# A two-layer hybrid decoder step: projection, LayerNorm and router logits in another order, and inverse roots by logarithm and exponential

### What is the reference?

```python
def _layernorm(x, g, b):
    xf = x.astype(jnp.float32)
    mu = xf.mean(-1, keepdims=True)
    var = jnp.square(xf - mu).mean(-1, keepdims=True)
    return ((xf - mu) * lax.rsqrt(var + LN_EPS) * g + b).astype(x.dtype)
...
    # end of the HGRN2 mixer, and of the retention mixer
    o = o * lax.rsqrt(jnp.mean(o * o, axis=-1, keepdims=True) + RMS_EPS) * norm_g
...
    o = (o - mu) * lax.rsqrt(var + GN_EPS)
...
        y_mix = jnp.einsum('bte,ed->btd', jnp.concatenate([ya, yb, yc], axis=-1), w_out[l])
        x = _layernorm(ALPHA * x + y_mix, ln1_g[l], ln1_b[l])
        x = _layernorm(ALPHA * x + _moe(x, router_w, router_b, ...), ln2_g[l], ln2_b[l])
...
    # in _moe; xt is (520, 1024), router_w (1024, 16)
    logits = (xt @ router_w + router_b).astype(jnp.float32)
    probs = jax.nn.softmax(logits, axis=-1)
    ...
```

### Which lines change?

The first half of the output projection (units 28 to 31, columns 0 to 511) stays as it was. Its last half (units 32 to 35, columns 512 to 1023) goes tile by tile, a bank for each tile; VectorE adds the residual, makes the statistics and normalises a tile as soon as its bank is whole, and TensorE puts the transposes and the logits of earlier tiles between the projections of later ones. Logits are made with tokens on partitions, so that nothing is turned back, and the bias is added by VectorE. ScalarE takes the root of one tile at a time. The first six splits of the experts are spread: two stand ahead of the logits, one after the shift, one after the gates, two after the routing. In the HGRN2 and retention mixers, square root on ScalarE and reciprocal on VectorE become Ln and Exp with scale -0.5 on ScalarE.

```diff
@@ -36,7 +36,7 @@
 MIX_UNITS = 2 * len(IN_PARTS) + 8
 PAIR_UNITS = 24
 PASS_UNITS = PAIRS * PAIR_UNITS
-QUAD_TURNS = 30
+QUAD_TURNS = 27
 
...
@@ -162,7 +159,7 @@
         ng = sb("ng", [P, 1])
         h0 = sb("h0", [P, 2, DEC_BATCH])
         rw = sb("rw", [P, KC, N_EXPERTS])
-        rb = sb("rb", [N_EXPERTS, 1])
+        rb = sb("rb", [P, N_EXPERTS])
         stats = sb("stats", [P, TILES, 24])
         mv = sb("mv", [P, TILES, 2])
...
@@ -466,7 +462,7 @@
             pool.dma_start(tab[:, P:TABLE_W], A["tables"][:, P:TABLE_W]).then_inc(s["tables_loaded"], 16)
             pool.dma_start(lev[:], A["levels"]).then_inc(s["tables_loaded"], 16)
             pool.dma_start(rw[:], A["router_w"].rearrange("(k p) e -> p k e", p=P)).then_inc(s["tables_loaded"], 16)
-            pool.dma_start(rb[:], A["router_b"].rearrange("(e o) -> e o", o=1)).then_inc(s["tables_loaded"], 16)
+            pool.dma_start(rb[:], A["router_b"].rearrange("(o e) -> o e", o=1).to_broadcast([P, N_EXPERTS])).then_inc(s["tables_loaded"], 16)
             for l in range(DEPTH):
...
@@ -742,57 +738,79 @@
                         op.then_inc(s[what], 1)
 
 
-                quads = []
-                for cc, half in W_OUT_ORDER:
-                    if half == 0:
-                        quads.append(turn())
-                    b = quads[cc]
-                    k0 = unit[0]
-                    unit_low(pe, l, k0)
-                    if cc == 0:
-                        pe.wait_ge(s["y_low"], l * 5 + (2, 5)[half])
+                def w_out_part(half, k0, tiles, place, first):
+
                     w = [mixer_split(k0, part).rearrange("p (k c) -> p k c", k=4) for part in range(2)]
-                    for t in range(TILES):
+                    for t in tiles:
                         r = rows_of(t)
                         for k in range(4):
                             for n, (a, bb) in enumerate(SPLIT3):
-                                op = nc.tensor.matmul(ps[0:r, b + t % 4, 256 * (t // 4):256 * (t // 4) + 256],
-                                                      ysT[:, bb, 4 * half + k, t * P:t * P + r], w[a][:, k, :],
-                                                      start=half + k + n == 0 and t < 4,
+                                op = nc.tensor.matmul(place(t, r), ysT[:, bb, 4 * half + k, t * P:t * P + r], w[a][:, k, :],
+                                                      start=half + k + n == 0 and first(t),
                                                       stop=half == 1 and k == 3 and n == 2, skip_group_check=True)
-                    op.then_inc(s["m_used"], 1)
+                    return op
+
+                quads = turn(), turn()
+                for cc, half in W_OUT_ORDER[:4]:
+                    b = quads[cc]
+                    unit_low(pe, l, unit[0])
+                    if cc == 0:
+                        pe.wait_ge(s["y_low"], l * 5 + (2, 5)[half])
+                    w_out_part(half, unit[0], range(TILES),
+                               lambda t, r: ps[0:r, b + t % 4, 256 * (t // 4):256 * (t // 4) + 256],
+                               lambda t: t < 4).then_inc(s["m_used"], 1)
                     unit[0] += 1
 
 
-                def logits(bank, th):
-
-                    for k in range(KC):
-                        op = nc.tensor.matmul(ps[0:N_EXPERTS, bank, 0:HALF], rw[:, k, :], x1T[:, k, th * HALF:(th + 1) * HALF],
-                                              start=k == 0, stop=k == KC - 1)
-                    op.then_inc(s["lgT_ps"], 1)
-
-                for t in range(TILES):
+                acc = turn()
+                turned = turn()
+                last_units = unit[0]
+
+                def w_out_tile(t):
+                    bank = acc + t if t < 4 else turned + 3
+                    for cc in range(2):
+                        for half in range(2):
+                            k0 = last_units + 2 * cc + half
+                            unit_low(pe, l, k0)
+                            op = w_out_part(half, k0, (t,), lambda t, r: ps[0:r, bank, 256 * cc:256 * cc + 256], lambda t: cc == 0)
+                            if t == 4:
+                                op.then_inc(s["m_used"], 1)
+                                unit[0] += 1
+                    if t < 4:
+                        op.then_inc(s["w_out_ps"], 1)
+
+                def turn_x1(t, b):
                     r = rows_of(t)
-                    pe.wait_ge(s["ln1_done"], l * TILES + NORM_ORDER.index(t) + 1)
-                    b = turn(apart=True)
+                    wait_apart(pe, s["ln1_done"], l * TILES + t + 1)
+                    pe.wait_ge(s["x1T_sb"], l * TILES + min(t, 3))
                     for k in range(KC):
                         op = nc.tensor.transpose(ps[:, b + k // 4, (k % 4) * P:(k % 4) * P + r],
                                                  x[0:r, t, k * P:(k + 1) * P], ident[0:r, 0:r])
                     op.then_inc(s["x1T_ps"], 1)
-                    if t == 3:
-
-                        pe.wait_ge(s["x1T_sb"], l * TILES + 3)
-                        logits(4 - b + 2, 0)
-                b = turn()
-                pe.wait_ge(s["x1T_sb"], (l + 1) * TILES)
-                logits(b, 1)
-                pe.wait_ge(s["lgT_sb"], l + 1)
-                b = turn(apart=True)
-                for t in range(TILES):
+
+                def logits(t):
                     r = rows_of(t)
-                    op = nc.tensor.transpose(ps[0:r, b, t * N_EXPERTS:(t + 1) * N_EXPERTS], lgT[:, t * P:t * P + r],
-                                             ident[0:N_EXPERTS, 0:N_EXPERTS])
-                op.then_inc(s["lg_ps"], 1)
+                    pe.wait_ge(s["x1T_sb"], l * TILES + t + 1)
+                    for k in range(KC):
+                        op = nc.tensor.matmul(ps[0:r, turned + 2, t * N_EXPERTS:(t + 1) * N_EXPERTS], x1T[:, k, t * P:t * P + r],
+                                              rw[:, k, :], start=k == 0, stop=k == KC - 1, skip_group_check=True)
+                    return op
+
+                w_out_tile(0)
+                w_out_tile(1)
+                turn_x1(0, turned)
+                w_out_tile(2)
+                turn_x1(1, turned)
+                logits(0)
+                w_out_tile(3)
+                turn_x1(2, turned)
+                logits(1)
+                w_out_tile(4)
+                turn_x1(3, turned)
+                logits(2)
+                logits(3)
+                turn_x1(4, turn())
+                logits(4).then_inc(s["lg_ps"], 1)
 
                 b = turn()
                 pe.wait_ge(s["mask_ready"], l + 1)
@@ -1083,9 +1101,11 @@
                        .then_inc(s["hg_out"], 16)
                 b = turn()
                 act.wait_ge(s["ms_ps"], l + 1)
-                nc.scalar.activation(quad4(b_b), ps[:, b:b + 4, 0:HALF], ACT.Sqrt, bias=eps[:, 1:2])
+                nc.scalar.activation(quad4(b_b), ps[:, b:b + 4, 0:HALF], ACT.Ln, bias=eps[:, 1:2])
                 act.drain()
-                act.sem_inc(s["ms_sqrt"], 1)
+                nc.scalar.activation(b_b[:], b_b[:], ACT.Exp, scale=-0.5)
+                act.drain()
+                act.sem_inc(s["ms_root"], 1)
...
@@ -1151,10 +1171,11 @@
                         swap(src, c_swapped[1])
                     b = turn()
                     act.wait_ge(s["cvar_ps"], n2)
-                    nc.scalar.activation(quad4(c_sq[j]), ps[:, b:b + 4, 0:HALF], ACT.Sqrt, bias=eps[:, 2:3])
+                    nc.scalar.activation(quad4(c_sq[j]), ps[:, b:b + 4, 0:HALF], ACT.Ln, bias=eps[:, 2:3])
                     act.drain()
-                    act.sem_inc(s["cvar_sqrt"], 1)
                     act.sem_inc(quad_free[b // 4], 1)
+                    for h in range(2):
+                        nc.scalar.activation(c_sq[j][:, h], c_sq[j][:, h], ACT.Exp, scale=-0.5).then_inc(s["cvar_root"], 1)
 
                 for p in range(len(IN_PARTS) + 1, len(IN_PARTS) + 2):
                     mixer_highs(p)
@@ -1163,14 +1184,12 @@
                     nc.scalar.activation(ysT[:, 0, k, :], y32[:, k, :], ACT.Copy).then_inc(s["y_high"], 1)
                 for p in range(len(IN_PARTS) + 2, MIX_UNITS // 2):
                     mixer_highs(p)
-                turns[0] += 4
+                turns[0] += 3
                 act.wait_ge(s["y_low"], (l + 1) * 5)
                 act.wait_ge(s["cs_out"], (l + 1) * 128)
                 for n, nm in enumerate(("ln1_g", "ln1_b")):
                     act.dma_start(lngb1[:, n, :], A[nm][l:l + 1, :].to_broadcast([P, D_MODEL])).then_inc(s["ln_loaded"], 16)
 
-                act.wait_ge(s["mv_ready"], l * (TILES + 1) + 1)
-                nc.scalar.activation(lnrs[:, :, 0], mv[:, :, 1], ACT.Sqrt, bias=eps[:, 0:1]).then_inc(s["std_ready"], 1)
                 def high(n, k):
 
...
@@ -1181,30 +1200,39 @@
                     for k in range(k0, k1):
                         high(n, k)
 
-                for t in range(TILES):
+                def root(i, t):
+
```

(127 more changed lines are left out.)

### What did one profiled run look like?

The page is one execution under the profiler, slowest core; times in us unless marked ns, Lnnn a source line. Parts: engine busy times, 40 slices in busy tenths (PEclk is TensorE's granted clock), DMA queues, the critical chain, the costliest instruction groups (busy, mean ns, idle before and its releaser), DMA issues.

```text
span 1608.8 us, 23002 instructions
## 1 busy us (share of the span) xinstructions
PE 1311.2 (82%) x8114; PEld 1139.3 (71%) x8114; DVE 1035.3 (64%) x1322; ACT 785.7 (49%) x847; POOL 100.6 (6%) x108
## 2 busy tenths in 40 slices
PE   7969989898359999999079699898971899999970
PEld 6968878787248777777079688886960677777750
DVE  3576444544638888887745764453544688888858
ACT  3532213220348888886325322232212688888851
POOL 5000101000060000000200001010002000000011
PEclk8986879899669999999579778998985899999995
DMA  9531313114369999998402102232325699999933
GB/s 276 171 103 53 94 53 109 53 57 157 105 216 396 383 392 394 390 390 303 171 27 79 40 28 68 82 91 66 101 87 205 218 385 394 385 392 394 391 146 147
DMA packets 147707, 321.49 MB, mean 200 GB/s; under 512 B 20600, under 2 KB 83760, under 8 KB 147504
## 3 DMA queue, kind: packets, MB, share of 16 engines
q1 hardware_dynamic: 102288, 248.02, 42.3%
q10 hardware_dynamic: 38624, 53.30, 9.6%
q0 software_dynamic: 6720, 19.17, 3.6%
HBM read 278.16 MB, written 42.31 MB: 199 GB/s over the span
## 4 chain that ended last, share of the span: by engine, by line
PE 60%; DVE 15%; issue 10%; ACT 6%; DVEq 4%; DMA 2%; ACTq 2%; POOL 1%; POOLq 0%
PE ps L555 16%; PE ps L841 10%; PE ps L864 8%; PE ps L759 7%; PE ps L563 5%; DVE ws L1763 4%; ACT ws L1178 2%; PE ps L823 1%; DVEq L1888 1%; PE ps L703 1%; DVE ws_more L1763 1%; DVE x L1735 1%; PE ps L712 1%; POOL xd L483 1%; PE ps L611 1%
## 5 line engine op out<-in xcount | busy, mean ns | idle before, releaser
L841 PE MATMUL ps<-ws,XeT 128*128 128x512 f32 x1152 | 282.8, 401 | 0.8 <-DVE XeT L1898 0.8
L555 PE MATMUL ps<-xsT,ws 128*128 128x260 f32 x2112 | 267.1, 289 | 9.9 <-DVE ws L1356 3.9
L555 PEld LDWEIGHTS ps<-xsT,ws 128*128 128x128 f32 x2112 | 264.0, 195 | 12.7 <-issue 4.9
L841 PEld LDWEIGHTS ps<-ws,XeT 128*128 128x128 f32 x1152 | 216.9, 191 | 51.6 <-issue 1.2
L1763 DVE TENSOR_TENSOR ws<-raw,ws 128x1024 fp32r<-128x1024 f32 x128 | 152.2, 1222 | 27.0 <-ACT ws L1178 26.8
L1178 ACT ACTIVATE ws<-raw 128x1024 fp32r<-128x1024 f32 x128 | 129.0, 1054 | 20.5 <-PE ps L864 16.0
L1383 DVE TENSOR_TENSOR ws<-raw,ws 128x1024 fp32r<-128x1024 f32 x64 | 75.4, 1219 | 90.5 <-ACT ws L935 88.8
L759 PE MATMUL ps<-ws,xsT 128*128 128x256 f32 (+1 forms) x960 | 115.3, 283 | 0.0
L1763 DVE TENSOR_TENSOR ws<-raw_a,ws 128x1024 fp32r<-128x1024 f32 x96 | 112.0, 1220 | 4.9 <-ACT ws L1178 4.9
L759 PEld LDWEIGHTS ps<-ws,xsT 128*128 128x128 f32 (+1 forms) x960 | 109.4, 170 | 5.6
L1178 ACT ACTIVATE ws<-raw_a 128x1024 fp32r<-128x1024 f32 x96 | 98.6, 1057 | 15.9 <-PE ps L841 15.9
(11 more groups left out here) (352 smaller groups left out, 1833.2 us busy)
## 6 DMA issues: line engine op xcount, KB each, us to landing
raw<-in_exp_w_up SPq DMA_DIRECT2D x96, 512.0 KB, 8.7
raw<-in_exp_w_gate SPq DMA_DIRECT2D x64, 512.0 KB, 8.6
raw<-in_w_in SPq DMA_DIRECT2D x56, 512.0 KB, 5.1
raw_b<-in_exp_w_gate SPq DMA_DIRECT2D x48, 512.0 KB, 9.0
raw_a<-in_exp_w_down SPq DMA_DIRECT2D x48, 512.0 KB, 5.1
raw_b<-in_exp_w_down SPq DMA_DIRECT2D x48, 512.0 KB, 7.8
raw_a<-in_exp_w_up SPq DMA_DIRECT2D x32, 512.0 KB, 8.8
raw<-in_exp_w_down SPq DMA_DIRECT2D x32, 512.0 KB, 8.6
```

The lines of the kernel that those rows point to most:

```text
L555: op = nc.tensor.matmul(ps[:, b + 2 * c + th, 0:HALF], w[a][:, k, c * P:(c + 1) * P], xsT[:, bb, 4 * half + k, th * HALF:(th + 1) * HALF], ...
L841: op = nc.tensor.matmul(ps[:, 2 * e + m, :], XeT[:, bb, e, 2 * q + kk, :], w[a][:, kk, :], start=q + kk + i3 == 0, stop=q == 3 and kk == 1 ...
```

### What were the times without the change?

| what | value |
| --- | --- |
| time, median of 3 (lowest to highest) | 1617.06 us (1607.89 to 1621.13) |
| the profiled execution's own time | 1610.59 us |
| its span in the profile | 1608.8 us |
| PE, PEld, DVE, ACT busy | 1311.2, 1139.3, 1035.3, 785.7 us |
| granted TensorE clock, mean | 0.878 of full speed |
| by engine, the chain that ended last | PE 60%, DVE 15%, issue 10%, ACT 6%, DVEq 4% |

### Faster or slower?

Run time went down by 1.6%.

The changed kernel took 1588.45 us (median of 6; 1584.99 to 1600.14) against 1617.45 us, a ratio of 0.9842 with a 95% interval of 0.9817 to 0.9868: faster by 1.6%. VectorE is busy for 995.8 us where it had 1035.3, ScalarE for 801.3 where it had 785.7.

A forecast was written before the change was run, and what follows sets the result against it. Bound: one dependent chain from output projection to logits. 363.9 + 28.8 + 5.8 + 3.2 + 1 = 402.7, logits at about 410, 12 us earlier; net 10.7 us a layer, 21 us in all: 1595 us, range 1583 to 1608.

The forecast's parts named there:

- The chain of the region: Layer 0, output projection to logits: last tile's projection ends at 402.7 us, logits at about 410, 12 us earlier.
- The net gain forecast: From projection to logits: 12 us earlier, less about 1.3 us given back, net 10.7 us a layer.
- 1 us of waiting for the first tile: TensorE, last half of the projection: about 1 us added for waiting on the first tile.
- Transposes, mis-sized: TensorE, before the last tile ends: three transposes at 1.94 us, 5.8 us added.
- The sum: TensorE's time to the last tile's projection end: 363.9 + 28.8 + 5.8 + 3.2 + 1 = 402.7 us.
- TensorE mostly idle: Kernel before, layer 0: TensorE mostly idle in the 29.8 us from last projection matmul to logits on VectorE.
- The strongest way to end slower: TensorE waits on VectorE at every tile, about 5 us each; extra table loads; about 1635 us; chance of slower 0.04.
- 4.7 forecast: VectorE per tile: residual, statistics, centring and finish take about 4.7 us against TensorE's 5.8, so it keeps up.
- the 21 us of gain: Whole kernel: net 10.7 us a layer, 21 us in all.
- The splits: Six weight splits precede the logits copy; after the change two splits on VectorE (2.4 us) remain before the logits.
- 1.3 us given back: After the logits: one split between shift and sum, one beside the position counts, cost about 1.3 us.
- The roots: Mixers: reciprocals of 3.40 us each leave VectorE, ScalarE gains one pass and perhaps a table load; counted as nothing.

### Why was the prediction right?

The sign, the size and the cause hold: 1588.45 us against a forecast of 1595 (1583 to 1608). How closely the chain was met is in part luck, as the points below say. The main cause of the measured gain is that VectorE's LayerNorm now runs under the last half of the output projection instead of after it. With only that order put back (the last half unit by unit, LayerNorm behind it, all else as changed) the kernel took 1625.2 us, 1.0051 of the kernel before, and the logits came 17 us a layer later than in the changed kernel. That is more than the 12.8 and 13.1 us that the change had gained at the logits, in part because tile by tile VectorE has 22.9 us of work behind the projection where the kernel before had 17.3.

- **The chain of the region.** Counted from the end of the retention mixer, the forecast had the last tile's projection end after 67.8 us and the logits after 75.1; measured were 68.0 and 74.7 us in layer 0 (before: 87.5). The net gain forecast was 10.7 us a layer; the two traces show 9.6 and 9.2 us at the experts' first matmul. The end of the projection met its mark because terms that were off cancelled: the first half took 30.4 us with 3.0 us of waits, where about 29 were counted (4.4 more), the transposes took 3.2 us less, and 1 us of waiting for the first tile did not come.
- **Transposes, mis-sized.** The sum took 1.94 us for the eight of a tile, from rows in which TensorE had just stood. Between projection matmuls eight of them cost 0.88 us of the chain. For three tiles that is 3.2 us less on TensorE before the last tile ends. The granted clock was 0.98 in that stretch; with LayerNorm behind the projection it was 0.58. The prediction also called TensorE mostly idle between projection and logits in the kernel before: from 393 to 422 us it is busy for 15.7 of 29 us, with transposes and logits at a granted clock of 0.76, so there was more than idle time to win.
- **A term that the sum lacked: the clock.** Part of the overlap's worth is not hidden work of VectorE but TensorE's speed. In the kernel with LayerNorm behind the projection, matmuls that nobody reads, put in to keep TensorE from standing, brought the logits forward by 4.3 us a layer; the ratio went from 1.0051 (1.0026 to 1.0076) to 1.0021 (1.0001 to 1.0040), intervals that overlap. So of the 17 us at least about 4 are the clock, which still fell once in that kernel; the other 13 or so are put down to the hidden work, as the remainder.
- **Two waits that the sum lacked.** TensorE waits for a second PSUM quad before it needs one: 1.29 us ahead of the projection, 1.71 us in its middle. With each wait put where the first write stands both vanish, the logits come 4.4 and 3.7 us earlier, and the kernel took 1582.1 us (ratio 0.9801, 0.9761 to 0.9842; the time alone does not part it from the changed kernel). Of that gain 3.0 us are the waits and most of the rest is the first half of the projection, which ran slowly behind the first wait. The 1 us of waiting for the first tile, which the sum did have, was not there.
- **The strongest way to end slower** was that TensorE would wait for VectorE at every tile. It did not: VectorE needed 4.6 us for a tile (4.7 forecast), TensorE 5.7 to 5.8 us of matmuls alone. (Its price was mis-added: 5 us at five tiles in two layers is 50 us, which less the 21 us of gain gives about 1646 us and not 1635.)
- **The splits.** The forecast counted their leaving the path as part of the gain and 1.3 us given back. With all six splits ahead of the logits again the logits themselves came 4.9 and 3.4 us later, but the experts started only 0.5 us later on average and the time was 1593.1 us (ratio 0.9852). Late splits free their buffers late, two weight loads of 512 KB then run beside the scatter, and that lands after 9.4 us instead of 6.2. From the logits to the experts' first matmul 3.2 and 3.9 us of the gain were given back, not 1.3.
- **The roots.** They were counted as nothing. In the kernel before, with nothing else changed, they gave 0.9995 (0.9971 to 1.0018), although VectorE loses 40 us of busy time.

What stays open: the two traces show 19 us of gain in the changed regions, the medians of all runs show 29 and the interval 21 to 30. The profiled execution of the kernel before was 6.9 us below its median and that of the changed kernel 4.5 us above; between kernels whose mixers and experts differ in nothing or in the roots alone, the stretch between the regions took 665 to 674 us. That is enough to cover the rest, but no run shows that it is all of it. Nor has any run the new form of the logits or the spread splits alone in the kernel before; only the new order was taken back by itself.

### What carries over to other kernels?

When a matmul stage is followed by a per-row stage on another engine, finish the matmul's output a tile at a time and let its last tiles run over the other engine's work: it hides that work and keeps TensorE from standing, so that its own small matmuls between are cheap (here 0.88 us for eight transposes that had taken 1.94). Wait for a buffer where its first write stands, not where it is handed out. Work that is shifted behind a critical point may hold buffers whose next loads then meet that point's transfers: follow what it frees, and measure the gain at the next stage and not at the point itself.

### What did the runs show of the hardware?

Short stands of TensorE are dearer than their length: eight 128x128 transposes took 1.94 us where TensorE stood between tiles (7.3 us, then 0.6 us each time in the kernel before; granted clock 0.50 from 399 to 407 us) and 1.03 to 1.06 us between other matmuls. Sixteen small logits matmuls took 3.43 us with LayerNorm behind the projection and 1.86 us in the changed kernel. A single stand of 1.29 us, behind two others of 1.30 and 2.55 us, went with 1.8 us more for the 240 matmuls behind it (30.4 us, where the last half needed 28.6): the granted clock was 0.50 for the first 3.6 us of them and 1.00 from 347 us on. Part of that slow start is there without the stand of 1.29 us too: in the kernel before the granted clock was 0.63 from 334 to 338 us.

Ln followed at once by Exp on ScalarE cost two table loads here, from the timeline of the changed kernel, 262 to 283 us:

```profile
276.17 1.28 ACT L1174 ACT_TABLE_LOAD   x1
277.46 1.13 ACT L1174 ACTIVATE y<-ps,eps 128x1040 f32<-128x1040 f32 x1
...
278.68 1.28 ACT L1178 ACT_TABLE_LOAD   x1
279.97 1.16 ACT L1178 ACTIVATE y<-y 128x520 f32<-128x520 f32 x2
```

The Trainium skill, "ScalarE: Activation LUTs", section "Table sets: the hidden batching unit", has a set that holds both functions, so that one load would do. In this program the trace shows two, 1.28 us each, and the measurement decides.
